# Order of ScalarE's and VectorE's work around the weight splits, in the first stage and at two post-norm borders of a fused model

### What does this kernel compute?

```python
def hybrid_token_mixer(h, w_in, swa_sinks, dn_conv_w, dn_a_log, dn_dt_bias, dn_norm, w_out, ...):
    proj = h @ w_in
    qa, ka, va, qb, kb, vb, qkv_c, z_c, b_c, a_c = jnp.split(proj, split_at, axis=-1)
    o_a = swa_sink_attention(...)          # sliding window, with sinks
    o_b = moba_attention(...)              # causal on one block here
    qkv_c = jax.nn.silu(causal_depthwise_conv(qkv_c, dn_conv_w))
    qc, kc, vc = jnp.split(qkv_c, 3, axis=-1)
    o_c = gated_delta_rule(l2_norm(qc), l2_norm(kc), vc, g, beta)
    o_c = rms_norm(o_c, dn_norm) * jax.nn.silu(z_c)
    return jnp.concatenate([o_a, o_b, o_c], axis=-1) @ w_out

def first_block(x, ...):
    h = rms_norm(x, mix_pre_norm)
    x = x + rms_norm(hybrid_token_mixer(h, ...), mix_post_norm)
    h = rms_norm(x, ffn_pre_norm)
    return x + rms_norm(conv_glu_ffn(h, w_up, conv_w, conv_b, w_down), ffn_post_norm)
```

### What does the change do?

In the mix stage some operations of ScalarE and VectorE change places with weight splits and with each other; TensorE's wait for the split of unit 16 moves from the front of the last output products to the point at which that unit is first read. In the post-norm the split of the next stage's second unit moves from before the first square to before the third, and VectorE's order of closing the half rows changes.

```diff
--- before.py
+++ after.py
@@ -505,6 +505,8 @@
         def post_act(act, n, last_unit):
 
             for b in range(4):
+                if b == 2:
+                    split_hi(act, last_unit + 2)
                 sum_done(act, n, b, last_unit)
                 nc.scalar.activation(act_tmp[:, b, :], ACC[b][:], ACT.Square, scale=D ** -0.5,
                                      accum_out=stat[:, 8 + b:9 + b]).then_inc(r_sq, 1)
@@ -539,12 +541,13 @@
             mean_square(0)
             times_rows(2)
             close(0)
+            mean_square(1)
             close(1)
-            mean_square(1)
+            close(2)
             times_rows(3)
-            close(2)
+            norm_lo(dve, n, gain, tiles=range(0, 2))
             close(3)
-            norm_lo(dve, n, gain)
+            norm_lo(dve, n, gain, tiles=range(2, KT))
 
         def rows_load(pool, k, v):
 
@@ -826,7 +829,6 @@
                     act.wait_ge(f.f, j + 1 + t)
                     nc.scalar.copy(act_hi[:, m, c], g[:, c]).then_inc(f.hi, 1)
                 split_hi(act, u + 4)
-                split_hi(act, u + 5)
 
             act.wait_ge(par_ok, 1)
             act.wait_ge(row_ps, 1)
@@ -2027,7 +2029,7 @@
             mm.then_inc(unit_used, 1)
             pe.wait_ge(f_o, 4)
             turn(ps[3], orow, 1, f_tr)
-            pe.wait_ge(lo_ready, u0 + O0 + 4)
+            pe.wait_ge(lo_ready, u0 + O0 + 3)
             for tb in range(TB):
                 pe.wait_ge(f_lo, tb + 1)
                 for t in range(PAIR):
@@ -2035,6 +2037,8 @@
                         mm = out_part(O0 + 2, 2, t, tb, h)
                 if tb:
                     mm.then_inc(unit_used, 1)
+                else:
+                    pe.wait_ge(lo_ready, u0 + O0 + 4)
                 for h in range(2):
                     for t in range(PAIR):
                         mm = out_part(O0 + 3, 3, t, tb, h, last=t == PAIR - 1)
@@ -2156,13 +2160,13 @@
             first_taps(4)
             at_copy(act, gs[2])
             lower_copies(3)
+            at_keep(act, gs[2], oT)
             first_taps(5)
-            at_keep(act, gs[2], oT)
-            at_exp(act, gs[3])
-            at_scale(act, gs[3])
-            lower_copies(4)
             silu(qT, 3)
             silu(vT, 5)
+            at_exp(act, gs[3])
+            lower_copies(4)
+            at_scale(act, gs[3])
             act.wait_ge(d_si, 3)
             nc.scalar.activation(sqT, qT, ACT.Square).then_inc(d_si, 1)
             act.wait_ge(unit_used, u0 + Z1 + 1)
@@ -2186,13 +2190,10 @@
             for tb in range(TB):
                 act.wait_ge(c_o, tb + 1)
                 nc.scalar.activation(osq[:, gs_(tb), :], four(ps[tb]), ACT.Square).then_inc(f_sq, 1)
-                if tb == 0:
-                    split_hi(act, u0 + O0 + 3)
             for tb in range(TB):
                 act.wait_ge(f_tr, tb + 1)
                 nc.scalar.copy(hT_hi[:, 4:8, tb * P:(tb + 1) * P], four(ps[2 + tb])).then_inc(f_hi, 1)
-            for r in range(2):
-                split_hi(act, u0 + O0 + 4 + r)
+                split_hi(act, u0 + O0 + 3 + tb)
 
         def mix_dve(dve, n, gs):
             u0 = first_unit["mix"]
@@ -2292,8 +2293,8 @@
             at_max(dve, gs[1])
             upper(1)
             other_taps(2)
+            at_recip(dve, gs[1])
             split_lo(dve, u0 + Q0 + 3)
-            at_recip(dve, gs[1])
             masked(2)
             upper(2)
             other_taps(3)
@@ -2399,11 +2400,11 @@
             new_values(3)
             rows_dve(0)
             squares(1)
+            split_lo(dve, u0 + Z1 + 3)
             low_rows(0)
             rows_dve(1)
-            split_lo(dve, u0 + Z1 + 3)
+            split_lo(dve, u0 + O0 + 3)
             low_rows(1)
-            split_lo(dve, u0 + O0 + 3)
             split_lo(dve, u0 + O0 + 4)
```

### Where does the old version spend its time?

The page is one execution under the profiler, slowest core; times in us unless marked ns, Lnnn a source line. Parts: engine busy times, 40 slices in busy tenths (PEclk is TensorE's granted clock), DMA queues, the critical chain, the costliest instruction groups (busy, mean ns, idle before and its releaser), DMA issues.

```text
span 1009.6 us, 16528 instructions
## 1 busy us (share of the span) xinstructions
PE 976.5 (97%) x6763; PEld 907.8 (90%) x6763; DVE 641.2 (64%) x803; ACT 497.1 (49%) x664; POOL 35.0 (3%) x46
## 2 busy tenths in 40 slices
PE   7999989699999999999999999999999999999996
PEld 7999988599999998999999999999899899999995
DVE  5765735578777777667667845554777665545453
ACT  5854452265545455544444544434565554443442
POOL 1000001010000000010000100000100000000000
PEclk9999999899999999999999999999999999999998
DMA  9842210465555553654554665565564247555541
GB/s 292 245 126 84 84 42 22 145 199 191 183 185 183 190 177 112 209 167 168 170 175 131 239 193 191 174 200 180 154 163 172 84 133 243 186 176 198 193 140 42
DMA packets 128590, 165.04 MB, mean 163 GB/s; under 512 B 20862, under 2 KB 111419, under 8 KB 128411
## 3 DMA queue, kind: packets, MB, share of 16 engines
q1 hardware_dynamic: 127067, 159.57, 48.9%
q0 software_dynamic: 1312, 4.68, 1.5%
q10 hardware_dynamic: 160, 0.07, 0.0%
HBM read 163.26 MB, written 1.05 MB: 163 GB/s over the span
## 4 chain that ended last, share of the span: by engine, by line
PE 88%; DVE 5%; ACT 3%; DMA 2%; issue 1%; POOL 0%; POOLq 0%; SPq 0%; DVEq 0%; ACTq 0%
PE ps L240 26%; PE ps L241 26%; PE ps L242 26%; PE ps L1798 2%; DVE w_lo L218 2%; PE ps L1177 1%; DMA raw<-in_w_in_dram 1%; ACT w_hi L204 1%; DVE union L2222 1%; PE ps L1198 1%; PE ps L451 1%; PE ps L1064 1%; PE ps L329 1%; PE ps L1793 1%; PE ps L1187 0%
## 5 line engine op out<-in xcount | busy, mean ns | idle before, releaser
L218 DVE TENSOR_TENSOR w_lo<-raw,w_hi 128x2048 fp32r<-128x2048 f32 (+2 forms) x149 | 338.9, 2277 | 161.1 <-ACT w_hi L204 161.1
L204 ACT ACTIVATE w_hi<-raw 128x2048 fp32r<-128x2048 f32 (+2 forms) x149 | 283.3, 1902 | 156.3 <-PE ps L242 151.0
L240 PE MATMUL ps<-hT_hi,w_hi 128*128 128x256 f32 x1192 | 339.7, 285 | 2.2 <-DVE hT_lo L412 1.7
L241 PE MATMUL ps<-hT_hi,w_lo 128*128 128x256 f32 x1192 | 337.2, 283 | 0.0
L242 PE MATMUL ps<-hT_lo,w_hi 128*128 128x256 f32 x1192 | 337.2, 283 | 0.0
L240 PEld LDWEIGHTS ps<-hT_hi,w_hi 128*128 128x128 f32 x1192 | 228.4, 192 | 4.7 <-issue 1.3
L241 PEld LDWEIGHTS ps<-hT_hi,w_lo 128*128 128x128 f32 x1192 | 228.5, 192 | 1.7
L242 PEld LDWEIGHTS ps<-hT_lo,w_hi 128*128 128x128 f32 x1192 | 228.4, 192 | 0.0
L240 PE MATMUL ps<-w_hi,act_hi 128*128 128x512 f32 x416 | 163.3, 392 | 0.0
L241 PE MATMUL ps<-w_hi,act_lo 128*128 128x512 f32 x416 | 162.4, 390 | 0.0
L242 PE MATMUL ps<-w_lo,act_hi 128*128 128x512 f32 x416 | 162.0, 389 | 0.0
(11 more groups left out here) (297 smaller groups left out, 909.1 us busy)
## 6 DMA issues: line engine op xcount, KB each, us to landing
raw<-in_mlp_w_dram SPq DMA_DIRECT2D x64, 1024.0 KB, 5.2
raw<-in_w_up_dram SPq DMA_DIRECT2D x22, 1024.0 KB, 5.1
raw<-in_a_w_in_dram SPq DMA_DIRECT2D x16, 1024.0 KB, 5.3
raw<-in_w_in_dram SPq DMA_DIRECT2D x12, 1024.0 KB, 6.9
raw<-in_w_down_dram SPq DMA_DIRECT2D x11, 1024.0 KB, 5.0
raw<-in_a_w_out_dram SPq DMA_DIRECT2D x8, 1024.0 KB, 4.9
raw<-in_w_out_dram SPq DMA_DIRECT2D x4, 1024.0 KB, 4.8
raw<-in_b_w_o_dram SPq DMA_DIRECT2D x4, 1024.0 KB, 4.9
```

The costliest lines, as they stand in the source:

```text
L204: nc.scalar.activation(w_hi[:, s, 0:n], raw[:, r, 0:n], ACT.Copy).then_inc(hi_ready, 1)
L218: nc.vector.tensor_tensor(w_lo[:, s, 0:n], raw[:, r, 0:n], w_hi[:, s, 0:n].bitcast(F32), ALU.subtract).then_inc(lo_ready, 1)
L240: nc.tensor.matmul(o, a[0], b[0], start=start, stop=False, skip_group_check=shared)
L241: nc.tensor.matmul(o, a[1], b[0], start=False, stop=False, skip_group_check=shared)
```

### What were the times without the change?

| what | value |
|---|---|
| time, median of 3 runs | 1012.67 us (1012.23 to 1013.81) |
| span of the profiled execution | 1009.6 us |
| TensorE busy | 976.5 us (97%) |
| VectorE busy | 641.2 us (64%) |
| ScalarE busy | 497.1 us (49%) |
| `split_lo`, line 218, 149 times | 338.9 us, 2277 ns each |
| `split_hi`, line 204, 149 times | 283.3 us, 1902 ns each |

### What was predicted before the run?

The prediction took TensorE to bound the kernel; gains of 6.5 + 6.5 + 2 - 0.5 = 14.5 us on its path gave 998.0 us, range 993.5 to 1004.0.

### Did it help?

Faster: a run takes 1.7% less time than it did.

The changed kernel takes 996.13 us (995.27 to 997.19, 4 runs) against 1012.45 us (1011.52 to 1013.81, 4 runs) of the kernel before: a recorded ratio of 0.9832, 95% interval 0.9813 to 0.9851; the two medians lie 16.3 us apart. The profiled execution has a span of 994.3 us, 15.3 us less than that of before.

The account below looks back on a forecast made before the run.

Parts of the forecast that it names:

- What binds: Whole span: TensorE binds, busy 976.5 of 1009.6 us, and waits for short operations that stand behind long weight splits.
- First stage: First stage: waits for the silu of V, a softmax scale and an attention copy touched; net gain 6.5 us.
- the price of the new order: First stage, ScalarE: added table loads of 1.28 us delay the copies of level 5 and Z; about 2 us new waits.
- the terms as given: First stage: waits of 4.3, 1.6 and 1.2 us, clock some 1.7 us, against about 2 us of new waits.
- Output projection: Output projection: waits of 4.3 and 0.5 us go, 48 matmuls take 10.9 instead of 12.56 us; net gain 6.5 us.
- the step that TensorE gains by starting unit 15 before unit 16 is split: Output projection: first half of unit 15 starts before unit 16 is split; no size of its own within the 6.5 us.
- Mix border: First post-norm border: squares of block 0 move ahead of a split, wait for X 2.8 to about 1.3 us; gain 2.
- the clock of the 24 warming matmuls: First post-norm border: warming matmuls perhaps run faster; with the shorter wait 1.5 to 3 us, taken as 2.
- Ffn border: Second post-norm border: the split now stands between the squares, expected to cost 0.5 us.
- The way to a slower kernel: Level 5: table loads delay ScalarE's copies, TensorE stalls, low clock spreads over the output projection; 1016 us; slower 0.02.
- the sum of 14.5 us: Whole kernel: 6.5 first stage, 6.5 output projection, 2 first border, less 0.5 second border, all on TensorE's path.

### Why was the prediction right?

The main cause: ScalarE and VectorE work through their lists in order, and short operations that TensorE needed (a reciprocal, a copy, the silus, a square) stood behind longer ones (splits of a weight unit, 1.9 us for the rounding on ScalarE and 2.3 us for the remainder on VectorE, or a softmax chain). In the first stage this cost 8.6 us of TensorE's time, in the output projection 6.8 us, the waits and the low clock behind them taken together. Each part alone, made on the kernel before, gave its gain whole: 1012.65 to 1004.19 us and 1012.65 to 1005.57 us. The whole change took 1012.45 to 996.13 us. The forecast was 998.0 us, from 993.5 to 1004.0. Point by point, with the gains read between the same operations of TensorE in the two traces:

- **What binds.** The forecast said that TensorE binds and that only its waits and its clock count. It held: its matmuls are the same 6763, VectorE's busy time stayed 641.2 us, ScalarE's grew by 3.4 us, and the kernel still became 16.3 us faster.
- **First stage, said 6.5 us, 8.6 in the trace, 8.5 run alone.** The mechanism was right: the waits for a softmax scale (1.6 us), an attention copy (1.2) and the silu of V (4.3) went, and the matmuls behind the last of them run at the full clock (3.81 us for two groups before, 2.38 us after). The term that was mis-sized is the price of the new order, said to be about 2 us of new waits; it is 0.5 us, for the copy of Z. The smaller errors: the terms as given, 7.1 of waits and 1.7 of clock less 2, make 6.8 and not 6.5; the clock gave 1.4; and up to the turn of V TensorE gained 7.8 us where the waits sum to 7.1. Silu and exponential now alternate, which adds table loads on ScalarE. The one for the exponential ends at 125.94 us, while ScalarE waits for VectorE's maximum until 126.45 us, so it costs nothing, and ScalarE's copies for level 5 of the triangular inverse were done at 129.6 us, before TensorE's products at 130.83 us, and caused no wait. The Trainium skill, page "ScalarE: Activation LUTs", section "What ACT_TABLE_LOAD costs", puts a switch of tables at about 1.28 us for the load and 1.38 us for a drain. The trace agrees on the load, 1.28 us, but the silu starts 1.29 us after its load started, with no drain seen; the measurement decides. With the silus put back behind the exponentials the wait returned as 5.7 us and the kernel took 1001.89 us, so the silus' place carries most of this stage; the other two moves were not tried one by one.
- **Output projection, said 6.5 us, 6.8 measured.** The size held, and the reason is only half what was said. That ScalarE's second square stood behind the split of unit 16, the stage's last unit of weights, is right: it ran at 159.99 us, 13.0 us earlier, where the whole stretch came only about 8 us forward, and VectorE makes the split of unit 15 from 161.42 us while GpSimd takes the power of the squares' sum, where before it sat idle for the square for 5.67 us. This order alone, on the kernel before, took TensorE's wait for the splits away. But the step that TensorE gains by starting unit 15 before unit 16 is split failed: in the new order that split ends at 168.2 us, before TensorE's turn of the last rows at 168.46 us, so there is nothing to start ahead of. With TensorE's single wait for both splits put back the kernel took 995.9 us, no difference that shows. Only on the old order is the finer wait worth something: there, alone, it cut the wait from 4.3 to 1.55 us and the time to 1008.35 us against 1013.53 on the same chip.
- **Mix border, said 2 us, 3.0 measured.** This is the end of the first stage, where TensorE waits for X. The wait fell from 2.79 to 1.31 us as forecast (about 1.3): the first square runs at 173.22 us, 6.8 us ahead of the end of the products, where before it ran 0.8 us ahead of it. VectorE's list up to the first close into X is unchanged, and with the first stage's or the output projection's part alone the wait stayed at 2.79 us, so the moved split did this; no run has this border's move alone. The other 1.55 us is the clock of the 24 warming matmuls behind the wait (2.84 us instead of 4.47), named as a possibility; it is in part luck, as warming behind a wait of 2.79 us was also seen at 2.84 us. What the forecast overlooked is that the fault is still there once: the first close has what it needs when GpSimd's power ends at 176.69 us, but it stands behind VectorE's product with the third square, for which VectorE sits idle for 3.82 us, and that square stands behind the moved split. The close runs at 180.49 us. Putting the close ahead of that product was not tried.
- **Ffn border, said -0.5 us, -2.3 measured.** This is the end of the next stage. The wait grew from 1.21 to 1.82 us, as forecast. The other 1.7 us was not: the 24 warming matmuls took 4.47 us instead of 2.84, at a granted clock of 0.77 over the stretch. With the split ahead of the squares again at this border alone, the wait was 1.21 us and the warming 2.84 us, at 994.62 us; by time this is within the noise of the changed kernel. Whether the 1.7 us belongs to the change stays open: with the silus put back the 1.82 us wait was followed by warming of 2.84 us, but two of three traces with that wait show slow warming and none of five with 1.2 us does.
- **The way to a slower kernel** that was named, table loads on TensorE's path at level 5 and a spreading low clock, did not come about: the granted clock from the turn of V on is 1.00, in the last output products too, and the wait 0.5 us.

That the sum of 14.5 us lay so close is partly luck. Between the two profiled executions the gain is 15.3 us (16.3 us between the medians): a first stage 2.1 us, a mix border 1.0 us and an output projection 0.3 us better than said, less an ffn border 1.8 us worse and a start that was 0.7 us later for reasons ahead of the change. The clock's gain of 1.55 us at one border and its loss of 1.7 us at the other almost cancel.

### What carries over to other kernels?

On an in-order engine, look at what each short operation on the way to the binding engine stands behind: here moving a few of them ahead of splits of 2 us and of a softmax chain, with no work removed, took 16.3 us off 1012.45. Make the order right first and then ask whether a finer wait still waits for anything; here the order alone took the wait of 4.3 us away, the finer wait alone cut it to 1.55 us, and together they gave no more than the order alone. Moving a long operation from in front of a chain into the middle of it helps only where the chain has slack at that place: the same move of a split shortened the wait at one border by 1.5 us and lengthened it at the other by 0.6 us. After such a change, look again for what the awaited operation now stands behind: here the close into X still has a 3.82 us idle time of VectorE in front of it.

### What did the runs show of the hardware?

TensorE's clock behind a wait is less certain than the wait. Over the traces of the two kernels and the six variants, the 24 warming matmuls behind a stage's end took 2.84 us in 9 of 9 cases behind a wait of 1.2 to 1.3 us. Behind a wait of 1.8 or 2.8 us they took 4.1 to 4.5 us in 5 of 7, and 2.84 us in the other two, with the same operations and the same wait at that border. Behind the waits of 4.3 and 5.7 us for the silu of V the next four turns took 1.08 to 1.09 us in all four runs that had one, against 0.60 us. In the kernel before, the start-to-start time of the 512-column matmuls behind the 4.3 us wait was 0.43 us and later 0.23 us, close to the ratio of the two levels, 1.2 and 2.4 GHz. One kernel, too, differs from run to run: of ten runs of the kernel before with the finer wait alone, six had a granted clock of 0.997 and took 1005.94 to 1008.37 us, and four had 0.990 to 0.992 and took 1009.28 to 1012.39 us. The Trainium skill, page "TensorE: Matmul & The Clock Gate", section "What's actually happening", says that the gate's timing does not start with the kernel, so that one kernel meets different numbers of slow matmuls from run to run; the ten runs and the two outcomes behind equal waits agree with it. A gain of clock behind a short wait, such as the 1.6 and 1.7 us here at the two borders, should therefore be forecast as a chance and not as a sum.
